# Two-layer hybrid decoder on one NeuronCore: the compressed attention branch moved from last to third of 13 attention tiles, tiles of the first 128 tokens first

## The chip, the core and the metric

The kernel runs on one NeuronCore of a Trainium2 chip. The metric is the device time of one execution in microseconds (us). The five engines of the core run their own instruction lists in order and wait for each other through semaphores: PE (TensorE, matrix products), DVE (VectorE), ACT (ScalarE), POOL (GpSimd) and SP (SyncE, which here only issues transfers).

## What is computed

The reference applies two layers to x of 256 tokens by 1024 values. The first half of a layer, cut to what matters here:

```python
proj = x @ w_in[i]                       # short convolution b, c, h; q; k, v of three branches; gates
conv_out = b_g * _causal_dwconv(c_g * h, short_conv_w[i])          # 512 wide
attn_out = _nsa(q, kc, vc, k_s, v_s, k_w, v_w, gates, ...)         # 8 heads of 64, 512 wide
mixed = _head_rmsnorm(jnp.concatenate([conv_out, attn_out], -1), head_norm_g[i])
x = _layer_norm(ALPHA * x + mixed @ w_out[i], ln1_g[i], ln1_b[i])
...
# _nsa: o_c attends to 15 compressed blocks of keys, o_s to selected keys, o_w to a window of keys
out = g[..., 0:1] * unchunk(o_c) + g[..., 1:2] * unchunk(o_s) + g[..., 2:3] * unchunk(o_w)
```

With 256 tokens the selected and the window branch both see all earlier tokens. The second half of a layer is a gated MLP with a short convolution, 2816 wide.

## The kernel before

Products are taken in float32 split into a high and a low part: `mm3` issues three matmuls (lines 1048, 1049, 1050) for one product. Weights come in units of 1 MB through three `raw` buffers: ACT writes the high part into `ring_hi` (`split_hi`, line 275), DVE the low part into `ring_lo` (`split_lo`, line 279), and the transfer of unit u+3 waits for `split_lo` of unit u. Units 15 to 18 hold `w_out`, 19 and later the MLP.

Attention goes by tiles. `att_units` lists twelve: branch (0 selected, 1 window) by token half t by key group, four tiles of t = 0 and eight of t = 1 (for t = 1 a tile holds two heads and 256 keys, for t = 0 four heads and 128 keys). The order is branch 0 with t = 0, then t = 1, then branch 1 likewise. A tile n passes through: `scores` (PE, into bank n % 2), `maxima` (DVE, lines 763 and 765), `exps` (ACT, line 456, sums through `accum_out`), `transpose_p` (PE, line 1117, into bank 6 + n % 2), `copy_pT` (DVE, line 773), `times_v` (PE, line 1130, into bank 2). When all tiles of one branch and half are in bank 2, `combine` (DVE, lines 782 to 797) scales them by gate over sum and adds them into `acc`; the first of a half writes `acc` alone. The next group may use bank 2 when `o_read` says that `combine` has read it.

The loop of PE runs over n: `scores(n + 2)`, `transpose_p(n + 1)`, pieces of the short convolution's projection (12 half pieces, `conv_unit`, `per_unit` says how many per turn), `times_v(n)`. DVE runs `maxima(n + 1)`, `copy_pT(n)` and the steps of a table `between`; ACT runs `exps(n)` and the steps of its own table. All three orders are written by hand; nothing moves them.

The compressed branch is a thirteenth tile at the end: `cmp_scores` (PE, 24 matmuls of 30 columns), a softmax on DVE and ACT written out after the loop (lines 963 to 984 and 570 to 572), `transpose_cmp`, `times_v_cmp` (line 1196) into banks 7 and 2.

The convolution's half of `mixed` goes through its own norm: `conv_square` (ACT), `mean_squares` (PE, line 1209), `copy_squares` (DVE), `conv_root_of` (POOL, lines 620 and 622), `roots_high` (ACT, line 464) and `roots_low` (DVE, line 817), `conv_roots` (PE, line 1219, spreads the roots over 64 channels each), `normalise_conv` (DVE, line 823), `mix_conv` (ACT) and `mix_conv_low` (DVE, line 826); for channel pairs 0 and 1 in turn. The heads go through `head_squares` (DVE, lines 801 and 803), a root on POOL, `scale_heads` (DVE, line 808), `heads_T` (PE, line 1239), `mix_high` (ACT, line 470) and `mix_low` (DVE, line 826).

The output product `out_product(t, c, k)` adds channel tile k (0 to 3 convolution, 4 to 7 heads) to half t and column half c. Before, k = 0 of t = 0 stands in turn 10 and k = 1 in turn 11 of the loop; the rest stands behind it. Then DVE adds the residual (`residual`, line 840), takes moments and normalises (line 857 first), t = 0 and then t = 1; PE transposes the result (line 1066) and the MLP begins with `up(0)`. The parameters of that norm are fetched by ACT (line 584) behind its last `mix_high`.

```python
per_unit = [2, 2, 2, 2, 1, 1, 1, 1, 0, 0, 0, 0]
for n in range(12):
    if n < 10:
        scores(L, n + 2)
    ...
    if n < 11:
        transpose_p(L, n + 1)
    for _ in range(per_unit[n]):
        conv_unit(L, *pieces.pop(0))
```

## Time and profile before

| what | us |
|---|---|
| three runs | 750.99, 753.57 (median), 756.83 |
| the profiled execution | 756.8 |
| its span, first to last instruction | 755.0 |
| PE busy in the span | 700.5 (93%) |
| DVE busy | 497.1 (66%) |
| ACT busy | 340.6 (45%) |
| POOL busy | 158.5 (21%) |

The granted clock of PE was 0.966 on average. The attention loop and the tail behind it take about 86 to 190 us of the span in layer 0 and 459 to 555 us in layer 1; the work of both is the same. Times in rows are us from the start of the span; a number in square brackets at a row's end is the time for which the engine stood idle just before, and what it waited for. One call of an fp32 product may show as two instructions.

### The profile page before, as it was taken

The numbers are of one execution on the slowest core, as the hardware profiler recorded it, in microseconds if no ns is written. First come the engines' busy times: TensorE is split into PE (matmuls) and PEld (weight loads), VectorE is DVE, ScalarE is ACT, GpSimd is POOL, SyncE is SP. The second block draws the span as 40 slices with busy tenths as digits, with TensorE's granted clock in tenths as the row PEclk, the third lists the DMA queues.
The fourth block names the chain that finished last, engine by engine and source line by source line (L and its number), as shares of the span: only waits on it lengthen the run. The fifth ranks groups of instructions, "written<-read, shape, count | busy, mean of one in ns | idle before, by whom it ended". The sixth has DMA issues, their size and how long they took to land.

```text
span 755.0 us, 11907 instructions
## 1 busy us (share of the span) xinstructions
PE 700.5 (93%) x4790; PEld 636.9 (84%) x4790; DVE 497.1 (66%) x697; ACT 340.6 (45%) x478; POOL 158.5 (21%) x62
## 2 busy tenths in 40 slices
PE   3999999967999999999969999998879999999994
PEld 2899998845999999999758999986669999999993
DVE  4555768486776666665683556688678765666636
ACT  4653545122555555544525534541157544555510
POOL 0000010031034444440020000102202544444301
PEclk9999999598999999999999999998989999999998
DMA  9871343121765445555524523421556655544301
GB/s 300 286 223 57 127 153 112 56 107 61 264 220 187 168 168 175 204 204 199 164 75 151 184 85 140 150 77 55 167 177 215 218 203 192 169 167 167 111 0 56
DMA packets 87099, 116.85 MB, mean 155 GB/s; under 512 B 5182, under 2 KB 73488, under 8 KB 87056
## 3 DMA queue, kind: packets, MB, share of 16 engines
q1 hardware_dynamic: 85328, 110.81, 43.9%
q10 hardware_dynamic: 1728, 5.44, 2.1%
q8 instruction: 30, 0.49, 0.3%
q14 instruction: 13, 0.11, 0.1%
HBM read 115.19 MB, written 1.05 MB: 154 GB/s over the span
## 4 chain that ended last, share of the span: by engine, by line
PE 82%; DVE 10%; POOL 2%; issue 2%; DMA 2%; ACT 0%; ACTq 0%; POOLq 0%; DVEq 0%; SPq 0%
PE bank L1048 25%; PE bank L1049 24%; PE bank L1050 24%; PE bank L1130 3%; DVE ring_lo L279 2%; PE bank L1117 2%; DVE stats L842 1%; DVE x_tok L840 1%; DMA x_tok<-in_x 1%; DVE x_tok L857 1%; DVE x_tok L860 1%; DMA raw<-in_w_in 1%; PE bank L1109 1%; POOL veps L620 1%; PE bank L1066 1%
## 5 line engine op out<-in xcount | busy, mean ns | idle before, releaser
L279 DVE TENSOR_TENSOR ring_lo<-raw,ring_hi 128x2048 fp32r<-128x2048 f32 x104 | 237.0, 2284 | 29.6 <-ACT ring_hi L275 27.4
L1048 PE MATMUL bank<-xh,ring_hi 128*128 128x256 f32 x896 | 256.3, 286 | 0.1
L1049 PE MATMUL bank<-xl,ring_hi 128*128 128x256 f32 x896 | 254.1, 284 | 0.0
L1050 PE MATMUL bank<-xh,ring_lo 128*128 128x256 f32 x896 | 254.1, 284 | 0.0
L275 ACT ACTIVATE ring_hi<-raw 128x2048 fp32r<-128x2048 f32 x104 | 198.0, 1908 | 27.7 <-DMA raw<-in_w_in 14.6
L1048 PEld LDWEIGHTS bank<-xh,ring_hi 128*128 128x128 f32 x896 | 172.6, 193 | 1.8 <-issue 0.9
L1049 PEld LDWEIGHTS bank<-xl,ring_hi 128*128 128x128 f32 x896 | 172.6, 193 | 0.8
L1050 PEld LDWEIGHTS bank<-xh,ring_lo 128*128 128x128 f32 x896 | 172.5, 193 | 0.0
L636 POOL COPY step_par<-ffn_par 128x16 f32 (+1 forms) x22 | 124.7, 5673 | 184.7 <-DVE work L873 184.7
L873 DVE SCALAR_TENSOR_TENSOR work<-bank,step_par,work 128x255 f32<-128x255 f32 (+1 forms) x176 | 72.6, 475 | 110.0 <-ACT work L486 110.0
L486 ACT ACTIVATE work<-bank,step_par 128x256 f32<-128x256 f32 x88 | 44.8, 560 | 136.4 <-PE bank L1050 115.2
L1048 PE MATMUL bank<-ring_hi,hTh 128*128 128x512 f32 (+1 forms) x240 | 87.7, 366 | 0.9 <-DVE hTl L885 0.9
L1050 PE MATMUL bank<-ring_hi,hTl 128*128 128x512 f32 (+1 forms) x240 | 87.3, 364 | 0.0
L1049 PE MATMUL bank<-ring_lo,hTh 128*128 128x512 f32 (+1 forms) x240 | 87.2, 363 | 0.0
L1048 PE MATMUL bank<-ring_hi,xh 128*128 128x512 f32 (+1 forms) x160 | 65.5, 409 | 11.8 <-DVE xl L826 7.0
L1049 PE MATMUL bank<-ring_lo,xh 128*128 128x512 f32 (+1 forms) x160 | 62.3, 389 | 0.0
L1050 PE MATMUL bank<-ring_hi,xl 128*128 128x512 f32 (+1 forms) x160 | 61.8, 386 | 0.0
L620 POOL TENSOR_SCALAR cstat<-cstat 128x8 f32<-128x8 f32 x4 | 4.4, 1112 | 267.0 <-DVE cstat L812 267.0
L1048 PEld LDWEIGHTS bank<-ring_hi,xh 128*128 128x128 f32 x160 | 32.4, 202 | 19.2 <-DVE ring_lo L279 9.3
L1048 PEld LDWEIGHTS bank<-ring_hi,hTh 128*128 128x128 f32 (+1 forms) x240 | 40.0, 167 | 8.9 <-issue 1.3
L1050 PEld LDWEIGHTS bank<-ring_hi,hTl 128*128 128x128 f32 (+1 forms) x240 | 40.0, 166 | 8.4
L1049 PEld LDWEIGHTS bank<-ring_lo,hTh 128*128 128x128 f32 (+1 forms) x240 | 40.0, 166 | 7.7
(158 smaller groups left out, 731.8 us busy)
## 6 DMA issues: line engine op xcount, KB each, us to landing
raw<-in_w_up SPq DMA_DIRECT2D x44, 1024.0 KB, 5.2
raw<-in_w_in SPq DMA_DIRECT2D x22, 1024.0 KB, 5.3
raw<-in_w_down SPq DMA_DIRECT2D x22, 1024.0 KB, 5.1
raw<-in_cmp_w SPq DMA_DIRECT2D x8, 1024.0 KB, 5.7
raw<-in_w_out SPq DMA_DIRECT2D x8, 1024.0 KB, 4.8
qkv<-in_ln_g ACTq DMA_DIRECT2D x4, 512.0 KB, 3.9
qkv<-in_ln_b ACTq DMA_DIRECT2D x4, 512.0 KB, 5.5
x_tok<-in_x ACTq DMA_DIRECT2D x2, 512.0 KB, 6.8
```

The lines of the kernel that those rows point to most:

```text
L275: nc.scalar.activation(ring_hi[slot_of(L, u)][:], raw[raw_of(L, u)][:], ACT.Copy).then_inc(hi_done, 1)
L279: eng.tensor_tensor(ring_lo[slot_of(L, u)][:], raw[raw_of(L, u)][:], ring_hi[slot_of(L, u)][:].bitcast(fp32), ALU.subtract).then_inc(split ...
L486: ins = nc.scalar.activation(ffn_y[:, odd, v, c, :], bank[4 + 2 * odd + v][:, SEQ * c:SEQ * (c + 1)], ACT.Identity, scale=step_par[:, odd, ...
L620: chain.mark(nc.gpsimd.tensor_scalar(eps_out, var, mul, eps, ALU.mult, ALU.add))
L636: nc.gpsimd.tensor_copy(step_par[:, odd].rearrange("p v c k -> p (v c k)"), ffn_par[:, bass.ds(s, 1)].rearrange("p o v c k -> p (o v c k)"))\
L840: chain.mark(V.scalar_tensor_tensor(xt, xt, ALPHA, bank[banks[t] + n][:], ALU.mult, ALU.add))
L873: ins = V.scalar_tensor_tensor(ffn_y[:, odd, v, c, back:], b[:, SEQ * c:SEQ * (c + 1) - back], step_par[:, odd, v, c, 2 - back:3 - back], ...
L1048: pe.matmul(dst, ah, bh, start=start, stop=False, **kw)
L1049: pe.matmul(dst, ah, bl, start=False, stop=False, **kw)
L1050: return pe.matmul(dst, al, bh, start=False, stop=stop, **kw)
L1117: ins = pe.transpose(bank[6 + n % 2][:, P * m:P * (m + 1)], probs[n % 2][:, P * m:P * (m + 1)], ident)
L1130: ins = pe.matmul(bank[2][:, HEAD * (NPAIR * g + h):HEAD * (NPAIR * g + h + 1)], probsT[n % 2][:, P * (kb * j + b):P * (kb * j + b + 1)], ...
```

## The change

The list of tiles is turned round: token half first, then branch, and the compressed branch is inserted as tile 2 (`CMP = 2`). Tiles 0 and 1 are branch 0 of t = 0 as before, 3 and 4 branch 1 of t = 0, 5 to 8 and 9 to 12 the two branches of t = 1. All three loops run over 13 tiles. The compressed products go to banks 2 and 3. The heads of t = 0 are then complete after turn 3, and their norm, transposes, `mix_high`, `mix_low` and four of their output products (k = 0, 1, 4, 5) stand within the loop, k = 6, 7 behind it. The roots of the first convolution pair and several `split_hi` and `split_lo` move to later turns.

```diff
+CMP = 2
+def att_tiles():
-    for br in range(2):
-        for t in range(TT):
+    for t in range(TT):
+        for br in range(2):
...
+    out.insert(CMP, None)
...
-        CMP_BANK = (7, 2)
+        CMP_BANK, HEADS_BANK = (2, 3), (3, 6)
...
+            def cmp_exp(L):
+                act.wait_ge(max_done, N_ATT * L + CMP + 1)
+                flat = probs[CMP % 2][:, 0:TT * NH * NBLK]
+                nc.scalar.activation(flat, flat, ACT.Exp, scale=SCALE).then_inc(exp_done, 1)
+
+            def heads_high(L, t):
+                act.wait_ge(mixT_done, 2 * L + t + 1)
+                for j in range(4):
+                    mix_high(4 + j, xh[:, 4 + j, P * t:P * (t + 1)], bank[HEADS_BANK[t]][:, P * j:P * (j + 1)])
...
+                between = {4: [lambda: split_hi(act, L, 15)], 5: [lambda: copy_c(L, 1)], 6: [lambda: split_hi(act, L, 16)],
+                           7: [lambda: conv_init(L, 1)], 8: [lambda: split_hi(act, L, 17)], 9: [lambda: roots_high(L, 0)],
+                           10: [lambda: mix_conv(L, 0), lambda: conv_square(L, 1)],
+                           11: [lambda: split_hi(act, L, 18), lambda: heads_high(L, 0)],
+                           12: [lambda: roots_high(L, 1), lambda: mix_conv(L, 1)]}
...
+                split_hi(act, L, 19)
                 split_hi(act, L, 20)
+                heads_high(L, 1)
...
-                for pair in range(2):
-                    conv_root_of(L, pair, chain)
-                for t in range(TT):
...
+                conv_root_of(L, 0, chain)
+                heads_root(L, 0, chain)
+                conv_root_of(L, 1, chain)
+                heads_root(L, 1, chain)
...
-                maxima(L, 2, chain)
+                cmp_softmax(L, chain)
                 copy_pT(L, 1)
                 split_lo(V, L, 13)
...
+                cmp_sums(L, chain)
...
+                between = {2: [lambda: combine(L, 0, chain), lambda: split_lo(V, L, 14)],
+                           3: [lambda: combine(L, 1, chain), lambda: combine(L, 2, chain)],
+                           4: [lambda: copy_squares(L, 0), lambda: split_lo(V, L, 15)],
+                           5: [lambda: conv_gate(L, 1), lambda: combine(L, 3, chain)],
+                           6: [lambda: head_squares(L, 0, chain), lambda: split_lo(V, L, 16)],
+                           7: [lambda: scale_heads(L, 0), lambda: conv_taps(L, 1, chain)],
+                           8: [lambda: roots_low(L, 0), lambda: split_lo(V, L, 17)],
+                           9: [lambda: conv_product(L, 1), lambda: combine(L, 4, chain), lambda: normalise_conv(L, 0)],
+                           10: [lambda: mix_conv_low(L, 0)],
+                           11: [lambda: heads_low(L, 0), lambda: split_lo(V, L, 18)],
+                           12: [lambda: copy_squares(L, 1)]}
...
                 roots_low(L, 1)
-                head_squares(L, 0, chain)
+                combine(L, 5, chain)
                 normalise_conv(L, 1)
-                combine(L, 5, chain)
+                head_squares(L, 1, chain)
                 mix_conv_low(L, 1)
-                head_squares(L, 1, chain)
                 split_lo(V, L, 19)
-                scale_heads(L, 0)
                 scale_heads(L, 1)
                 split_lo(V, L, 20)
...
+                heads_low(L, 1)
...
-                per_unit = [2, 2, 2, 2, 1, 1, 1, 1, 0, 0, 0, 0]
+                per_tile = [2, 2, 2, 1, 1, 1, 1, 1, 1, 0, 0, 0, 0]
+                out_at = {11: (0, 1), 12: (4, 5)}
+                for n in range(N_ATT):
+                    if n + 2 == CMP:
+                        cmp_scores(L)
+                    elif n + 2 < N_ATT:
                         scores(L, n + 2)
+                    if n + 1 == CMP:
+                        transpose_cmp(L)
+                    elif n + 1 < N_ATT:
                         transpose_p(L, n + 1)
...
-                    if n == 2:
+                    if n == 3:
                         mean_squares(L, 0)
-                    if n == 8:
+                    if n == 9:
                         conv_roots(L, 0)
+                    if n == 10:
+                        heads_T(L, 0)
+                    for k in out_at.get(n, ()):
+                        out_k(L, 0, k)
+                    if n == CMP:
+                        times_v_cmp(L)
+                    else:
+                        times_v(L, n)
                 mean_squares(L, 1)
+                for k in (6, 7):
+                    out_k(L, 0, k)
+                pe.wait_ge(exp_done, N_ATT * (L + 1))
                 conv_roots(L, 1)
+                for k in (0, 1):
+                    out_k(L, 1, k)
                 for k in (2, 3):
+                    ins = out_k(L, 0, k)
+                ins.then_inc(y1_done, 1)
+                for k in (2, 3):
+                    out_k(L, 1, k)
                 heads_T(L, 1)
```

The bodies of `cmp_softmax` and `cmp_sums` are the softmax that stood behind the loop of DVE; `heads_low` is the loop of four `mix_low` for one half; `out_k` is the two products (c = 0, 1) of one k.

On PE, at the end of the loop (the names are PSUM banks and operands: `kcTh` and `kcTl` the compressed keys, `probs` a tile's probabilities, `probsT` their transposes, `work` the heads, `ring` with `xh` or `xl` the output product), before:

```order
704 L1109 MATMUL bank<-cmask_b,ident_b 128x2x128
705 L1117 MATMUL bank<-cst,probs 128x128 x4
706 L1130 MATMUL bank<-qkv,probsT 128x64 x4
707 L1048 MATMUL bank<-ring_hi,xh 128x512
708 L1049 MATMUL bank<-ring_lo,xh 128x512
709 L1050 MATMUL bank<-ring_hi,xl 128x512
710 L1048 MATMUL bank<-ring_hi,xh 128x512
711 L1049 MATMUL bank<-ring_lo,xh 128x512
712 L1050 MATMUL bank<-ring_hi,xl 128x512
713 L1048 MATMUL bank<-kcTh,qTh 128x30
```

Now, from the last tile's scores:

```order
730 L1143 MATMUL bank<-cmask_b,ident_b 128x2x128
731 L1151 MATMUL bank<-cst,probs 128x128 x4
732 L1280 MATMUL bank<-cst,work 128x128 x4
733 L1169 MATMUL bank<-qkv,probsT 128x64 x4
734 L1151 MATMUL bank<-cst,probs 128x128 x4
735 L1082 MATMUL bank<-ring_hi,xh 128x512
736 L1083 MATMUL bank<-ring_lo,xh 128x512
737 L1084 MATMUL bank<-ring_hi,xl 128x512
```

The output product stood between the last scores but one tile's values and the next transposes; now the heads' transposes (732) stand in turn 10, and the last tile's transposes (734) come before the first output product (735).

On DVE, from the maxima of the last tile (tile 11 before, 12 now) on (`smax`, `nmax` maxima, `hTl` the roots' low part, `cmax` and `rsum` the compressed softmax), before:

```order
102 L763 TENSOR_REDUCE smax<-bank 128x2
103 L765 TENSOR_SCALAR nmax<-smax 128x2
104 L773 COPY probsT<-bank 128x512
105 L279 TENSOR_TENSOR ring_lo<-raw,ring_hi 128x2048
106 L773 COPY probsT<-bank 128x512
107 L969 TENSOR_TENSOR probs<-bank,cst 128x120 x2
108 L973 TENSOR_REDUCE cmax<-probs 128x16
109 L975 TENSOR_TENSOR probs<-probs,cmax 128x240
110 L978 TENSOR_REDUCE rsum<-probs 128x4x2 x2
111 L983 TENSOR_TENSOR probs<-probs,cst 128x120 x2
112 L812 COPY cstat<-bank 128x8
```

Now:

```order
119 L792 TENSOR_REDUCE smax<-bank 128x2
120 L794 TENSOR_SCALAR nmax<-smax 128x2
121 L802 COPY probsT<-bank 128x512
122 L882 SCALAR_TENSOR_TENSOR xl<-bank,par,xh 128x128 x4
123 L297 TENSOR_TENSOR ring_lo<-raw,ring_hi 128x2048
124 L802 COPY probsT<-bank 128x512
125 L868 COPY cstat<-bank 128x8
126 L873 TENSOR_TENSOR hTl<-croot,hTh 128x512
```

The compressed softmax has left this place, and the low part of the first half's heads (122) has come into it.

On ACT, at the same place (`probs,rsum` a tile's exponentials, `conv_sq` the convolution's squares, `hTh` the roots, `xh` the operands of the output product), before:

```order
57 L470 ACTIVATE xh<-conv_o,par 128x256 x2
58 L456 ACTIVATE probs,rsum<-bank,nmax 128x256 x2
59 L436 ACTIVATE conv_sq<-conv_o 128x512
60 L456 ACTIVATE probs,rsum<-bank,nmax 128x256 x2
61 L275 ACTIVATE ring_hi<-raw 128x2048
62 L572 ACTIVATE probs<-probs 128x240
```

Now:

```order
56 L498 ACTIVATE xh<-conv_o,par 128x256 x2
57 L454 ACTIVATE conv_sq<-conv_o 128x512
58 L474 ACTIVATE probs,rsum<-bank,nmax 128x256 x2
59 L293 ACTIVATE ring_hi<-raw 128x2048
60 L498 ACTIVATE xh<-bank,par 128x128 x4
61 L474 ACTIVATE probs,rsum<-bank,nmax 128x256 x2
62 L492 ACTIVATE hTh<-croot 128x512
```

The exponentials of the last two tiles (58, 61) now stand behind the operands of the convolution (56, 57) and of the heads (60).

## Rows read from the trace of the kernel before

**Rows 1.** Page, part 1: busy us (share of the span) x instructions.

```profile
PE 700.5 (93%) x4790; PEld 636.9 (84%) x4790; DVE 497.1 (66%) x697; ACT 340.6 (45%) x478; POOL 158.5 (21%) x62
```

**Rows 2.** Windows, layer 0: PE, PEld, DVE, ACT, POOL busy, PE clock, DMA, GB/s.

```profile
130.00:136.00 6.00, 5.37 (x20) 4.65 (x20) 5.22 (x8) 4.17 (x10) 0.00 (x0) 0.55 0.00 0
136.00:142.00 6.00, 6.00 (x31) 6.00 (x29) 0.00 (x0) 0.00 (x0) 0.00 (x0) 0.50 0.57 175
142.00:148.00 6.00, 6.00 (x26) 5.42 (x25) 2.82 (x9) 0.40 (x1) 0.00 (x0) 0.52 0.00 0
```

**Rows 3.** Timeline (start, us, engine), both layers: tile 11's transposes, first MLP product.

```profile
130.77 1.12 PE L1117 MATMUL bank<-cst,probs 128*128 128x128 f32 x4 [0.63 <-ACT probs L456]
189.97 0.55 PE L1048 MATMUL bank<-xh,ring_hi 128*128 128x256 f32 x1
503.56 0.66 PE L1117 MATMUL bank<-cst,probs 128*128 128x128 f32 x4 [0.63 <-ACT probs L456]
555.23 0.55 PE L1048 MATMUL bank<-xh,ring_hi 128*128 128x256 f32 x1
```

**Rows 4.** Timeline, PE in the tail of layer 1: waits for operands.

```profile
524.80 0.47 PE L1048 MATMUL bank<-ring_hi,xh 128*128 128x512 f32 x1 [1.58 <-DVE xl L826]
...
529.23 0.66 PE L1239 MATMUL bank<-cst,work 128*128 128x128 f32 x4 [1.45 <-DVE work L808]
...
534.00 0.47 PE L1048 MATMUL bank<-ring_hi,xh 128*128 128x512 f32 x1 [1.90 <-DVE xl L826]
```

**Rows 5.** Timeline, layer 1: one turn of the loop on PE and DVE.

```profile
490.62 0.38 PE L1048 MATMUL bank<-kTh,qTh 64*128 64x256 f32 x1
...
491.65 0.60 PE L1117 MATMUL bank<-cst,probs 128*128 128x128 f32 x4
492.00 0.36 PE L1048 MATMUL bank<-xh,ring_hi 128*128 128x256 f32 x1
...
493.51 1.00 PE L1130 MATMUL bank<-qkv,probsT 128*128 128x64 f32 x8
493.61 0.68 DVE L763 TENSOR_REDUCE smax<-bank 128x2 f32<-128x512 f32 x1
...
495.01 0.68 DVE L817 TENSOR_TENSOR hTl<-croot,hTh 128x512 fp32r<-128x512 f32 x1
...
495.60 0.66 PE L1117 MATMUL bank<-cst,probs 128*128 128x128 f32 x4
```

**Rows 6.** Timeline, tail of layer 1: steps of DVE, and POOL beside one.

```profile
522.40 0.16 DVE L782 TENSOR_TENSOR coef<-rsum,egate 128x8 f32<-128x8 f32 x1
...
524.17 0.87 DVE L826 SCALAR_TENSOR_TENSOR xl<-conv_o,par,xh 128x256 fp32r<-128x256 f32 x2
...
526.29 2.28 DVE L279 TENSOR_TENSOR ring_lo<-raw,ring_hi 128x2048 fp32r<-128x2048 f32 x1
526.57 2.06 POOL L620 TENSOR_SCALAR mstat<-mstat 128x8 f32<-128x8 f32 x1 [2.99 <-DVE mstat L803]
```

**Rows 7.** Timeline, PE, layer 1: output product, compressed scores, mean squares, compressed products, roots.

```profile
504.86 0.48 PE L1048 MATMUL bank<-ring_hi,xh 128*128 128x512 f32 x1
...
506.34 0.18 PE L1048 MATMUL bank<-kcTh,qTh 128*128 128x30 f32 x1
...
508.94 0.66 PE L1117 MATMUL bank<-cst,probs 128*128 128x128 f32 x4
...
514.15 1.01 PE L1209 MATMUL bank<-cst,conv_sq 128*128 128x2 f32 x8
...
519.90 1.02 PE L1196 MATMUL bank<-stage,probsT 120*128 120x512 f32 x2
520.36 0.62 PE L1219 MATMUL bank<-ident_r,hTh 128*128 128x128 f32 x1
```

**Rows 8.** Timeline, layer 1: the first norm begins; page, part 6: its parameters.

```profile
542.98 0.75 DVE L857 SCALAR_TENSOR_TENSOR x_tok<-x_tok,mv,qkv 128x512 f32<-128x512 f32 x1
...
qkv<-in_ln_b ACTq DMA_DIRECT2D x4, 512.0 KB, 5.5
```

More of the change, by code:

```diff
@@ new lines, in cmp_sums @@
+            def cmp_sums(L, chain):
+                dve.wait_ge(exp_done, N_ATT * L + CMP + 1)
+                sc = probs[CMP % 2][:, 0:TT * NH * NBLK].rearrange("p (t h c) -> p t h c", t=TT, h=NH)
+                for t in range(TT):
+                    ins = V.tensor_reduce(rsum[:, 2, t].rearrange("p (g i) -> p i g", g=NG),
+                                          sc[:, t].rearrange("p (i g) c -> p i g c", g=NG), AX.X, ALU.add)
+                chain.mark(ins)
+                chain.wait()
+                for t in range(TT):
+                    ins = V.tensor_tensor(sc[:, t], sc[:, t], bcast(cst[:, C_M01 + NBLK * t:C_M01 + NBLK * (t + 1)], 1,
+                                                                    [P, NH, NBLK]), ALU.mult)
+                ins.then_inc(cmp_p, 1)
@@ L828, in mix_conv_low, with heads_low @@
             def mix_conv_low(L, pair):
-                for j in (2 * pair, 2 * pair + 1):
-                    dve.wait_ge(mix_hi, 12 * L + j + 1)
+                for m in range(2):
+                    j = 2 * pair + m
+                    dve.wait_ge(mix_hi, 12 * L + MIX_AT[j, 0] + 1)
                     mix_low(j, xl[:, j, :], xh[:, j, :], conv_o[:, j, :])
+            def heads_low(L, t):
+                dve.wait_ge(mix_hi, 12 * L + MIX_AT[4, t] + 4)
+                for j in range(4):
+                    tok = slice(P * t, P * (t + 1))
+                    mix_low(4 + j, xl[:, 4 + j, tok], xh[:, 4 + j, tok], bank[HEADS_BANK[t]][:, P * j:P * (j + 1)])
             def residual(L, which, t, n, banks, chain):
@@ L980, in _ @@
-                chain.mark(ins)
-                chain.wait()
-                for t in range(TT):
-                    ins = V.tensor_tensor(sc[:, t], sc[:, t], bcast(cst[:, C_M01 + NBLK * t:C_M01 + NBLK * (t + 1)], 1,
-                                                                    [P, NH, NBLK]), ALU.mult)
-                ins.then_inc(cmp_p, 1)
-                copy_squares(L, 1)
-                copy_pT(L, 12)
-                combine(L, 3, chain)
-                combine(L, 4, chain)
```

194 lines of the change are left out of this document (80 added, 114 removed).

## The prediction

> **What bounds the kernel now.** I read the page first: PE is busy for 93% of the span, DVE for 66%, ACT for 45% [rows 1]. A time can only fall where PE waits or runs at its lower clock, so I next read windows of the granted clock, then PE's waits in the stretch that the change touches, then single turns of the loop. In layer 0 the clock is 0.50 to 0.55 (1.2 of 2.4 GHz) from 130 to 148 us while PE shows as busy [rows 2]. It fell where tile 11's transposes had waited 0.63 us, after turns without wide products. Layer 1 has the same wait of 0.63 and keeps its clock there [rows 3]. That is dear: from this point to the first MLP product layer 0 takes 189.97 - 130.77 = 59.2 us, layer 1 takes 555.23 - 503.56 = 51.7; 7.5 us apart with the same work. The waits of PE in the tail of layer 1 are 1.58, 1.45 and 1.90 [rows 4] and 0.63 ahead of them [rows 3]: 5.6 us a layer that more work in front could fill. Within the loop up to tile 10 PE hardly waits: in the turn shown, scores take 1.03, transposes 0.35, a half piece of the convolution 1.51, the values 1.00, without a gap [rows 5].
>
> **The change part by part,** on the times of layer 1. All work stays; its place moves.
>
> *Head of the loop.* Compressed scores take 2.60 [rows 7] where a tile's scores of 1.03 stood, and the two compressed products, 1.02 in their row [rows 7] and 0.9 with overlap, where a tile's values of 1.00 stood. Their softmax on DVE and ACT, out of sight of PE now, lies beside convolution pieces (two of 1.5 in each of turns 0 to 2), so I cost it at nothing; if that cover went it would be some 2 us of DVE. PE is the bound up to turn 5. To the end of turn 5, now 490.62 [rows 5], it gets 1.6 and 0.8 more by these, and one half piece (1.5) less, which stands in turn 8: 491.5.
>
> *Turns 6 to 11.* DVE needs 1.40 per tile for maxima and copy [rows 5], 1.77 per `combine`, 2.12 for `head_squares` and two `mix_low` of 0.87 together, so 1.3 for the squares, and 2.28 per `split_lo` [rows 6]; other 512-wide steps take 0.7 [rows 5], and four taps 1.7 (an estimate, twice the pair of 0.87). What the diff gives each turn:
> turn 6: 1.40 + 1.3 + 2.28 = 5.0;
> turn 7: 1.40 + 0.7 + 1.7, and a wait of 0.8 for POOL's root of the heads, 4.6;
> turn 8: 1.40 + 0.7 + 2.28, and a wait of 1.2, because `roots_low` now needs `roots_high`, which ACT runs behind tile 9's exponentials: 5.5;
> turn 9: 1.40 + 0.7 + 1.77 + 0.7 = 4.6;
> turn 10: 1.40 + 0.87 = 2.3.
> The 1.2 is 2.0 from a tile's maxima to the end of its exponentials [rows 5] and some 0.6 for `roots_high`, less the 1.40 that DVE has to do meanwhile. That is 22.0. PE needs 1.03 + 0.35 + 1.51 + 1.00 = 3.9 in each of turns 6 to 8, 3.3 in turn 9 (roots of 0.9 for the piece) and 2.8 in turn 10: 17.8. So DVE becomes the bound here. POOL's 0.8 is from the row in which its first step took 2.06 and ended with a `split_lo` that had begun 0.28 before it [rows 6]; the same pair now stands in turn 6, and the power behind it takes, by my estimate, as long again. At best that wait is 0.
>
> Times: DVE's first `combine` of the compressed branch waits for its product, at 478.3 by the same additions; then 3.1 for the rest of it and the next, turn 4 (1.40 + 0.1 + 2.28) and turn 5 (1.40 + 0.7 + 1.77) put the maxima of tile 7 at 489.2. Those of tile 8 come at 494.2, the next at 498.8, 504.3, 508.9 and 511.2 (tile 12). From maxima to transposes takes 495.60 - 493.61 = 2.0 [rows 5]; for tiles 11 and 12 it is more, for ACT first runs `mix_conv` and `conv_square`, then a `split_hi` and `heads_high`, ahead of their exponentials: 511.3 and 515.2. PE reaches these transposes, from 491.5 on with its turns, at 496.4, 500.3, 504.8, 509.7 and 513.05: waits of 0, 0.5, 1.5, 1.6 and 2.15, together 5.8. Behind PE's wait in turn 11 stand the first two k of the output product, ready to run, since its list is in order and has the transposes first.
>
> *To the heads of t = 1.* One k costs 506.34 - 504.86 = 1.48 [rows 7]. From 515.55: two k, values, two k, values, 7.9, to 523.5; then `mean_squares`. From there to `conv_roots` takes 6.2 now [rows 7], with two `combine` of DVE and low clock in it; they are gone, and I take 5 (between 4.5 and 6.2): 528.5, of which k = 6, 7 cover 3.0 and 1.2 is a wait. Then roots 0.9 and six k, 8.9: 538.4. Now `heads_T` to the first product of the heads takes 534.00 - 529.23 = 4.8 for two halves [rows 4]; for one I take 2.3. That product begins at 540.7, now 534.00: 6.7 later, for the five more k (7.4 us) ahead of it fill next to no wait on balance; behind it 24 matmuls of the output product are left, 5.5 us.
>
> *To the MLP.* DVE ends the last `mix_low` at 541.4; residual and moments are five steps, 3.2, so the norm could begin at 544.6. Its parameters are fetched behind ACT's last `mix_high`, at 540.3 and 540.65, and land 5.5 later [rows 8]: 546.1. This is a new wait of 1.6 that is hidden now; it is worth 0.8, for the root (0.8 later now) is then ready. From the norm to the MLP takes 555.23 - 542.98 = 12.25 [rows 3, 8]: 546.2 + 12.25 - 0.8 = 557.6, against 555.2. At full clock a layer becomes **2.4 us longer**; with POOL and parameters at their best it is 0.8, with the root chain at 6.2 it is 3.6.
>
> *Queues.* The transfers of units 18 to 22 wait for `split_lo` 15 to 19 and are issued up to 10 us later; each is split 10 us or more after that, against 5 us of transfer, so nothing. POOL's order follows the new order of its inputs.
>
> *Clock.* From 502.7 (last convolution piece) to 515.6 PE has only narrow products, and waits 5.2 us in it. Layer 0 lost its clock after less than half of that, with 0.63 of waiting [rows 2, 3]; layer 1 did not, so neither is certain. I take half clock from about 506 until the output products are half done, in both layers. PE's work from there, 8.3 us with the products, grows by 6.8; 3.8 of it fills the waits of 1.6 and 2.15: **3.0 us**. The bounds are 0 (clock held) and 7.5, what the fall cost layer 0.
> The Trainium skill (page "TensorE: Matmul & The Clock Gate", Part 1) makes idleness of PE what lowers its clock, and activity what restores it. By that the clock would hold through turns with short waits, and the sum would be the first rival's. The row speaks against taking it so simply: PE was busy for 5.37 of 6 us in the window where the clock fell.
>
> **Sum.** Layer 1: 2.4 + 3.0 = +5.4. Layer 0: the same less the 7.5 that it now loses, -2.1. Together +3.3 on the profiled execution's 756.8 us (its span is 755.0): **760.1 us**. That execution was as slow as the slowest of the three runs; their median is 753.57, against which the forecast is 0.9% longer. A change within 1% of the median, 746.0 to 761.1, is about what a measurement of this kernel can't tell from none.
>
> **The rivals.**
> *The clock holds* in both layers: 756.8 + 2.4 + 2.4 - 7.5 = 754.1. For it: layer 1 kept its clock through narrow turns once. Against it: the waits are now three times as long. Chance 0.22. This is the case that the skill's page would give.
> *PE covers everything, faster:* the waits of 5.8 and 1.2 vanish, and the clock holds: 754.1 - 2 x 7.0 = 740.1. For it: DVE is busy only 66% of the span [rows 1], and 5.6 us of waits are there to be filled. Against it: DVE's 22.0 against PE's 17.8 in turns 6 to 10. It needs DVE steps that overlap by 4 us more than these rows do. Chance 0.08.
> *Half clock at the head of the loop too, slower:* the compressed scores are 24 products of 30 columns, and in layer 0 they ran wholly within the low stretch [rows 2]. Now they stand where PE is the bound. If the clock falls there before the two convolution pieces and the transposes of turn 0 (3.4 us), these take 3.4 longer and nothing absorbs it: 760.1 + 2 x 3.4 = 766.9. It decides from one such fall per layer. For it: few columns for 2.6 us; against it: wide products right before and behind. Chance 0.18.
> That the change does not do what it says I leave out: the orders show it.
>
> **How the numbers follow.** The forecast has 0.47, the rest, 0.05, is for what I have not seen. Its own range is 756 to 764 (2.4 by 0.8 to 3.6 in each layer, the clock's 3.0 by a few us). For 8 in 10 I go from 748, some way from the held clock towards the fast case, to 768, just past the slow one. Faster by over 1%: 0.09, the fast case and a little. Slower: 0.18 from the slow case, and about 0.4 of the forecast's 0.47 lies above 761.1, 0.19: 0.37. Within 1%: 0.54.
>
> **What would show it.** Right: DVE without gaps from turn 6 to 10 but for `scale_heads` and `roots_low`; PE waiting for exponentials by 1 to 2 us at tiles 10, 11 and 12; DVE idle for 5 us or more ahead of `copy_squares` of the second pair; the norm's first step ending a wait for its parameters; the first MLP product later against the loop's head than now in layer 1 (555.2 on this scale). Wrong: PE without waits in the late turns, a first product of the heads of t = 1 before 534 on this scale, or a clock of 1.00 throughout with a time below 750.

## The result: 1.3% slower, and the profile after

The changed kernel took 763.72 us in the median of four executions (759.66 to 765.11), the kernel before 752.28 in four beside it (750.75 to 756.83). The ratio is 1.0133, 95% interval 1.0071 to 1.0195. A ratio is estimated over executions of both kernels beside each other and is not the quotient of the medians; in the experiments it leaves out, as disturbed, the executions of before over 1.5% above its fastest (15 of 58; with them the ratios of the means would be 0.1 to 0.6 points lower). The forecast of 760.1 is 3.6 us under the median, which lies within the forecast's own range of 756 to 764; "within 1%", the likeliest of the three outcomes, did not come about. The profiled execution after took 765.11 us (span 763.2) against 756.8 (span 755.0) before: 8.2 us of span are to be found.

The page shows the same work and next to the same share of PE [rows 1]:

```profile
PE 701.6 (92%) x4790; PEld 636.6 (83%) x4790; DVE 497.2 (65%) x697; ACT 339.3 (44%) x478; POOL 159.8 (21%) x62
```

I cut both spans at two marks: the transposes of the second hidden block, which stand ahead of the loop, and the first MLP product. All that the change touches lies between them; I call it the stage. The first mark before, then the rows after that answer to [rows 3, 4, 7, 8], in timelines (start, us, engine, line, operation, wait in brackets):

```profile
85.74 0.28 PE L1151 MATMUL bank<-cst,hid 30*128 30x30 f32 x2 [0.37 <-ACT hid L443]
...
458.51 0.28 PE L1151 MATMUL bank<-cst,hid 30*128 30x30 f32 x2
```

```profile
86.85 0.28 PE L1190 MATMUL bank<-cst,hid 30*128 30x30 f32 x2 [0.59 <-ACT hid L461]
...
178.44 0.75 DVE L920 SCALAR_TENSOR_TENSOR x_tok<-x_tok,mv,qkv 128x512 f32<-128x512 f32 x1 [2.50 <-DMA qkv<-in_ln_b]
...
190.98 0.56 PE L1082 MATMUL bank<-xh,ring_hi 128*128 128x256 f32 x1
...
461.96 0.28 PE L1190 MATMUL bank<-cst,hid 30*128 30x30 f32 x2
...
492.82 0.68 DVE L792 TENSOR_REDUCE smax<-bank 128x2 f32<-128x512 f32 x1
...
499.64 0.69 DVE L864 TENSOR_TENSOR work<-work,mroot 128x512 f32<-128x512 f32 x1 [0.41 <-POOL mroot L647]
...
504.45 0.69 DVE L873 TENSOR_TENSOR hTl<-croot,hTh 128x512 fp32r<-128x512 f32 x1 [1.01 <-ACT hTh L492]
...
509.26 0.66 PE L1151 MATMUL bank<-cst,probs 128*128 128x128 f32 x4 [1.27 <-ACT probs L474]
...
513.82 0.68 DVE L792 TENSOR_REDUCE smax<-bank 128x2 f32<-128x512 f32 x1
...
514.13 0.66 PE L1151 MATMUL bank<-cst,probs 128*128 128x128 f32 x4 [1.36 <-ACT probs L474]
...
517.88 0.66 PE L1151 MATMUL bank<-cst,probs 128*128 128x128 f32 x4 [1.81 <-ACT probs L474]
...
527.19 1.00 PE L1248 MATMUL bank<-cst,conv_sq 128*128 128x2 f32 x8
...
528.24 0.17 DVE L868 COPY cstat<-bank 128x8 f32<-128x8 f32 x1 [7.37 <-PE bank L1248]
...
532.04 0.30 PE L1258 MATMUL bank<-ident_r,hTh 128*128 128x128 f32 x1 [0.96 <-DVE hTl L873]
...
543.90 0.50 PE L1082 MATMUL bank<-ring_hi,xh 128*128 128x512 f32 x1 [1.62 <-DVE xl L882]
...
550.00 0.75 DVE L920 SCALAR_TENSOR_TENSOR x_tok<-x_tok,mv,qkv 128x512 f32<-128x512 f32 x1 [2.37 <-DMA qkv<-in_ln_b]
...
551.59 0.66 PE L1100 MATMUL bank<-cst,x_tok 128*128 128x128 f32 x4 [2.60 <-DVE x_tok L923]
...
562.53 0.55 PE L1082 MATMUL bank<-xh,ring_hi 128*128 128x256 f32 x1
```

| stretch | before | after | difference |
|---|---|---|---|
| start to the first mark, layer 0 (same code) | 85.74 | 86.85 | +1.1 |
| stage, layer 0 | 104.23 | 104.13 | -0.1 |
| from there to the mark of layer 1 (same code) | 268.54 | 270.98 | +2.4 |
| stage, layer 1 | 96.72 | 100.57 | +3.9 |
| the rest (same code) | 199.8 | 200.7 | +0.9 |

In this pair the stages account for 3.8 of the 8.2 us; 4.4 arise where the code is the same. Most of the +2.4 is PE's clock at the head of layer 1, where PE comes out of a wait at half clock and this time stayed there longer. Windows (length; busy us of PE, PEld, DVE, ACT, POOL; PE's clock, DMA share, GB/s), of before and then of after:

```profile
88.00:94.00 6.00, 6.00 (x50) 5.66 (x49) 5.17 (x8) 2.83 (x5) 0.00 (x0) 1.00 0.12 24
...
389.00:401.00 12.00, 10.62 (x44) 8.74 (x45) 8.40 (x8) 3.85 (x5) 0.13 (x1) 0.86 0.56 175
...
456.00:462.00 6.00, 5.88 (x50) 5.35 (x49) 3.05 (x12) 2.23 (x4) 0.00 (x0) 1.00 0.47 175
...
508.00:514.00 6.00, 6.00 (x35) 5.53 (x35) 2.86 (x10) 0.50 (x2) 0.00 (x0) 0.72 0.55 178
514.00:520.00 6.00, 5.48 (x22) 3.86 (x22) 4.46 (x11) 2.43 (x2) 1.84 (x2) 0.72 0.00 0
```

```profile
88.00:94.00 6.00, 6.00 (x33) 6.00 (x33) 3.87 (x12) 0.66 (x2) 0.00 (x0) 0.54 0.00 0
...
94.00:100.00 6.00, 6.00 (x45) 5.65 (x44) 2.81 (x7) 0.00 (x0) 0.00 (x0) 0.89 0.47 178
...
142.00:148.00 6.00, 4.81 (x23) 4.41 (x24) 4.42 (x8) 3.83 (x10) 0.00 (x0) 0.59 0.00 0
...
148.00:154.00 6.00, 6.00 (x28) 4.92 (x26) 0.88 (x2) 0.00 (x0) 0.00 (x0) 0.84 0.52 175
...
389.00:401.00 12.00, 8.50 (x28) 6.80 (x29) 7.43 (x9) 2.83 (x5) 1.71 (x2) 0.72 0.40 126
...
514.00:520.00 6.00, 4.06 (x25) 3.58 (x26) 4.42 (x8) 3.82 (x10) 0.00 (x0) 0.88 0.00 0
...
520.00:526.00 6.00, 6.00 (x28) 4.99 (x27) 0.87 (x2) 0.00 (x0) 0.00 (x0) 0.83 0.53 178
```

From 389 to 401 us the clock was 0.86 before, 0.72 after, 1.7 us of full clock in these 12 (0.50 is the lower level, 1.2 of 2.4 GHz; what lies between is a window with both). Another part does not belong to unchanged code at all: the half clock that begins behind the first norm, within the stage, runs past the stage's end, and longer now. In the 10 us behind the first MLP product the clock was 0.89 and 0.90 before (layers 0 and 1), 0.83 and 0.81 after, which is 0.6 us of the +2.4 and the whole +0.9 of the last row. So about 1.5 of the 4.4 us hang on the stage.

The first two rows after are the loop's head in layer 0: the clock fell to 0.54 while PE shows as busy for 6.00 of 6 us, right behind the compressed scores and a wait of 0.59 ahead of them. Before, it was 1.00 there in both layers (88 to 94, 456 to 462). The other rows are the late turns: 142 to 154 and 514 to 526 after, which answer to [rows 2], and 508 to 520 before. These last show what the prediction did not look at: layer 1 of before had half clock there too, 0.72 in two windows against 0.88 and 0.83 after.

What the timeline after shows besides: PE waits for exponentials by 1.27, 1.36 and 1.81 us at tiles 10 to 12 of layer 1; DVE stands idle for 7.37 us ahead of the second copy_squares; and the norm's first step ends a wait of 2.50 or 2.37 us for its parameters. The chain that ended last shows the transfer behind that:

```profile
171.09 7.33 DMA qkv<-in_ln_b
```

### The profile page after: what moved, and what is told of

Same layout as the page of the kernel before. It is cut to its first block, busy times and chain, and to the rows that moved or that the text cites. A ratio compares the mean times of both kernels' runs of the same rounds, so it can differ in the third digit from the quotient of the medians.

```text
span 763.2 us, 11911 instructions
## 1 busy us (share of the span) xinstructions
PE 701.6 (92%) x4790; PEld 636.6 (83%) x4790; DVE 497.2 (65%) x697; ACT 339.3 (44%) x478; POOL 159.8 (21%) x62
## 4 chain that ended last, share of the span: by engine, by line
PE 77%; DVE 11%; DMA 4%; issue 3%; POOL 2%; ACT 2%; ACTq 0%; POOLq 0%; DVEq 0%; SPq 0%
PE bank L1082 24%; PE bank L1083 24%; PE bank L1084 23%; DMA qkv<-in_ln_b 2%; DVE ring_lo L297 2%; DVE x_tok L920 1%; PE bank L1169 1%; DMA x_tok<-in_x 1%; DVE stats L905 1%; PE bank L1100 1%; DVE x_tok L923 1%; DMA raw<-in_w_in 1%; DVE x_tok L903 1%; PE bank L1151 1%; ACT probs L474 1%
## 5 line engine op out<-in xcount | busy, mean ns | idle before, releaser
L666 POOL COPY step_par<-ffn_par 128x16 f32 (+1 forms) x22 | 127.4, 5795 | 186.2 <-DVE work L936 186.2
L474 ACT ACTIVATE probs<-bank,nmax 128x128 f32<-128x128 f32 (+1 forms) x64 | 26.2, 418 | 56.2 <-DVE nmax L794 56.2
```

The costliest lines, as they stand in the source:

```text
L474: ins = nc.scalar.activation(probs[n % 2][:, keys * j:keys * (j + 1)], bank[n % 2][:, keys * j:keys * (j + 1)], ACT.Exp, bias=nmax[:, n % ...
L666: nc.gpsimd.tensor_copy(step_par[:, odd].rearrange("p v c k -> p (v c k)"), ffn_par[:, bass.ds(s, 1)].rearrange("p o v c k -> p (o v c k)"))\
```

## The experiments

Each is read by four numbers: the time from the first mark to the first roots (it holds the loop's head), the stage, the median, and the ratio to before on the same chip. Without a fall of the clock at the loop's head the first is 47.7 us; falls show as 49.2 (+1.5) or 50.8 (+3.1), and nothing in between. "Less falls" is the stage without these. The two profiles of the kernel after differ by up to 0.4 us in it, those of `tail` and `tail_again`, which are also one kernel, by 1.4: a smaller difference between two single profiles shows nothing. Expectations that name the first compressed score count from 0.2 us behind the mark. The diffs are condensed to the steps that move.

| kernel | mark to roots, layers 0 / 1 | stage, 0 / 1 | less falls, 0 / 1 | median us | ratio (95%) |
|---|---|---|---|---|---|
| after | 50.8 / 47.7 | 104.1 / 100.6 | 101.0 / 100.6 | 763.7 | 1.013 (1.007 to 1.020) |
| after_again | 50.8 / 49.2 | 103.8 / 102.5 | 100.7 / 101.0 | 761.7 | 1.011 (1.003 to 1.019) |
| early_params | 47.7 / 47.7 | 96.8 / 98.7 | 96.8 / 98.7 | 756.1 | 1.006 (1.002 to 1.011) |
| order_pe | 50.8 / 49.2 | 98.5 / 98.8 | 95.4 / 97.3 | 754.3 | 1.005 (1.002 to 1.009) |
| both | 50.8 / 50.7 | 96.2 / 98.8 | 93.1 / 95.8 | 752.0 | 0.997 (0.993 to 1.002) |
| out_none | 47.7 / 50.7 | 102.4 / 105.6 | 102.4 / 102.6 | 766.8 | 1.018 (1.010 to 1.026) |
| filler | 50.8 / 49.2 | 102.0 / 100.3 | 98.9 / 98.8 | 759.9 | 1.014 (1.005 to 1.023) |
| cmp_spread | 47.8 / 47.7 | 100.1 / 101.0 | 100.1 / 101.0 | 759.8 | 1.013 (1.003 to 1.022) |
| dve_light | 48.9 / 47.3 | 101.9 / 102.1 | 98.8 / 100.6 | 757.9 | 1.010 (1.006 to 1.014) |
| tail | 47.7 / 49.2 | 90.0 / 90.2 | 90.0 / 88.7 | 738.3 | 0.984 (0.974 to 0.993) |
| tail_again | 47.7 / 47.7 | 91.4 / 90.1 | 91.4 / 90.1 | 738.6 | 0.985 (0.978 to 0.991) |
| tail_spread | 47.8 / 49.2 | 90.1 / 91.6 | 90.1 / 90.1 | 739.9 | 0.986 (0.980 to 0.992) |
| tail_filler | 50.8 / 47.7 | 91.8 / 89.1 | 88.7 / 89.1 | 738.9 | 0.982 (0.977 to 0.988) |

(In dve_light all of mark to roots is 1.9 shorter, so its 48.9 and 47.3 hold falls of 3.1 and 1.5.)

**The parameters' transfer.** In ACT's steps:

```diff
-    12: [roots_high(L, 1), mix_conv(L, 1)]}
+    12: [ln_params(L), roots_high(L, 1), mix_conv(L, 1)]}
 ...
     heads_high(L, 1)
-    act.wait_ge(pv_done, ...); act.wait_ge(rope_done, ...)
-    for a, w in enumerate((ln1_g, ln1_b)): act.dma_start(...)
```

> The transfer of the first norm's parameters, which ACT issues behind its last mix_high, moves to the head of ACT's work of turn 12, some 30 us earlier. Theory: the waits of 2.50 us (layer 0, 178.44) and about as much (layer 1, 550.00) that the norm's first step has for it vanish, the norm then waits for its root or for the residual, 0.1 to 0.8 us: 1.7 to 2.4 us less per layer, 3.4 to 4.8 us in all against the kernel after. Rival: something else ends as late (root, residual, half clock of PE): within 1 us.

The norm's first step has no wait now; its second waits 0.79 for POOL's root (timeline of layer 1):

```profile
540.02 0.75 DVE L922 SCALAR_TENSOR_TENSOR x_tok<-x_tok,mv,qkv 128x512 f32<-128x512 f32 x1
...
541.57 0.75 DVE L925 SCALAR_TENSOR_TENSOR x_tok<-x_tok,rstd,qkv 128x512 f32<-128x512 f32 x1 [0.79 <-POOL rstd L649]
...
552.64 0.55 PE L1084 MATMUL bank<-xh,ring_hi 128*128 128x256 f32 x1
```

Layer 1 is 1.9 us shorter, as expected; the clock fell at the loop's head in neither kernel there. Layer 0 gained 4.2 less falls; by more than the wait, and its late turns had the clock in another pattern, so I go by layer 1. The median fell by 5.6 to 7.6 us (against the two of the kernel after), more than the 3.4 to 4.8 expected. The theory stands; the wait was worth 1.9 us in layer 1, and the same edit on top of the next one (`both` against `order_pe`) 2.3 and 1.5.

**The order of PE's list.**

```diff
 # turn 11
-    transpose_p(L, 12)
-    out_k(L, 0, 0); out_k(L, 0, 1)
+    out_k(L, 0, 0); out_k(L, 0, 1)
+    transpose_p(L, 12)
 # turn 12
+    mean_squares(L, 1)
     out_k(L, 0, 4); out_k(L, 0, 5); times_v(L, 12)
-    mean_squares(L, 1)
```

> PE's list alone is changed: turn 11's two output k of the first 128 tokens stand ahead of the transposes of tile 12 instead of behind them, and the second mean_squares stands ahead of turn 12's output products. Theory (PE's waits in the late turns are lost time, since ready work stands behind the waiting transposes): the waits of 1.05 (layer 0) and 1.81 (layer 1) at tile 12 and of 0.96 at the second roots vanish: 1.5 to 2 us less per layer, 3 to 4 in all. Rival: PE only runs ahead of DVE there and waits later (conv roots, heads of the second 128 tokens): within 1 us.

Tile 12's transposes no longer wait, and DVE's wait ahead of copy_squares is 0.99 (timeline, layer 1):

```profile
513.85 0.60 PE L1151 MATMUL bank<-cst,probs 128*128 128x128 f32 x4
...
516.17 0.17 DVE L868 COPY cstat<-bank 128x8 f32<-128x8 f32 x1 [0.99 <-PE bank L1248]
...
540.25 0.75 DVE L920 SCALAR_TENSOR_TENSOR x_tok<-x_tok,mv,qkv 128x512 f32<-128x512 f32 x1 [2.66 <-DMA qkv<-in_ln_b]
```

Less falls, layer 1 is 3.3 us shorter, layer 0 5.6 (there the clock also held through the late turns). The theory holds at a higher price than the expected 1.5 to 2: the wait for parameters is still in these figures (2.66), and DVE's chain to the last heads starts earlier too. How the gain divides between the two moves, of the products and of `mean_squares`, was not run.

> The early transfer of the norm's parameters and the new order of PE's list (turn 11's products ahead of the transposes, second mean_squares at the head of turn 12) together. Theory (the two are independent losses on the path to the MLP): in layer 1, from the first compressed score to the first MLP product, 100.36 us in the kernel after fell to 98.47 with the first and 98.59 with the second (this one with a clock of 0.72 for 6 us at the loop's head); together 96.4 to 97, and a median 8 to 10 us under the control. Rival: with the products earlier the root of the norm or the residual is the next thing late, and only one of the two gains is left: 98 to 98.5, 5 to 6 us under the control.

Less falls, 93.1 and 95.8: 7.9 and 4.8 under after, and 9.7 us in the median under the control. For layer 1, 96.4 to 97 were expected; 98.8 came, outside that range, with a fall of 3.0 in it, and 95.8 without. The two gains nearly add up (1.9 and 3.3 alone, 4.8 together in layer 1), so the two losses are next to independent. With both mended, the changed kernel is level with before (0.997).

**The control,** the kernel after once more:

> The kernel after, unchanged, as the control beside which the three other runs of this batch are read: 1.0 to 1.7% slower than before, by the first measurement. If PE's clock under the compressed scores falls by chance (it fell in layer 0 alone in the first trace), it falls in another pattern here.

The same +1.1%; the head's falls came in another pattern, 3.1 and 1.5.

**The products behind the loop.**

```diff
-    out_at = {11: (0, 1), 12: (4, 5)}
+    out_at = {}
 ...
     mean_squares(L, 1)
-    for k in (6, 7):
+    for k in (0, 1, 4, 5, 6, 7):
         out_k(L, 0, k)
```

> The part of the change that puts output products of the first 128 tokens among the later tiles is undone: k = 0, 1, 4 and 5 stand with 6 and 7 behind the loop and behind the second mean_squares. Theory (the products bought nothing, since they stand behind waiting transposes and ahead of mean_squares, which starts DVE's chain to the last heads): DVE's wait of 7.4 to 7.7 us ahead of the second copy_squares falls to 2 us or less, the second heads' products begin as early or earlier, and the time is within 2 us of the control or up to 4 below it. Rival (they fill PE's waits, as the change means them to): the six products' 5.8 us now stand bare behind the loop, 3 to 5 us per layer, 6 to 10 in all above the control.

My theory fell. DVE's wait ahead of copy_squares did fall, to 3.67 us in both layers, but the next wait took its place: normalise_conv waits 5.32 us (5.14 in layer 1) for the roots, which stand behind six k on PE. In layer 0, without wide products, the clock stayed at 0.50 (timeline and windows):

```profile
148.93 0.17 DVE L868 COPY cstat<-bank 128x8 f32<-128x8 f32 x1 [3.67 <-PE bank L1248]
...
159.68 0.69 DVE L879 TENSOR_TENSOR conv_o<-conv_o,bank 128x512 f32<-128x512 f32 x1 [5.32 <-PE bank L1258]
```

```profile
136.00:142.00 6.00, 5.53 (x24) 4.82 (x23) 4.11 (x11) 5.74 (x16) 0.00 (x0) 0.50 0.00 0
...
142.00:148.00 6.00, 5.40 (x25) 5.22 (x25) 3.26 (x4) 0.21 (x2) 0.00 (x0) 0.50 0.35 111
```

Less falls, a layer is 1.4 to 2.0 us longer than after, and the median 5.1 above the control, short of the rival's 6 to 10. So the products among the late tiles were of some use, part of it perhaps through the clock; by `order_pe`, what they cost lay in where they stood relative to the transposes and mean_squares.

**Dummy products in the late turns.**

```diff
+    for _ in range({9: 5, 10: 5, 11: 8}.get(n, 0)):
+        pe.matmul(bank[4][:], ident_r[:], wh[:, 0, 0:512], start=True, stop=True)
     transpose_p(L, n + 1)
```

> Dummy 512-column products (18 per layer: 5, 5 and 8) stand ahead of the transposes in turns 9, 10 and 11, into a free PSUM bank; nothing of the computation changes. Theory (half clock in the late turns costs some 3 us a layer, as forecast): the granted clock stays at 1.00 from 142 to 154 us in layer 0 and from 514 to 526 in layer 1, and the time falls by 2 to 3 us per layer, 4 to 6 in all. Rival 1 (PE waits for DVE there anyway): the clock holds and the time is the same within 1 us. Rival 2 (the dummies of 0.23 us each are not hidden in the waits): up to 4 us per layer longer.

```profile
142.00:148.00 6.00, 5.80 (x36) 4.92 (x36) 4.43 (x8) 3.91 (x11) 0.00 (x0) 1.00 0.00 0
...
148.00:154.00 6.00, 6.00 (x38) 5.24 (x36) 0.96 (x2) 0.00 (x0) 0.00 (x0) 1.00 0.55 178
...
514.00:520.00 6.00, 6.00 (x33) 4.89 (x32) 3.92 (x6) 0.97 (x5) 0.00 (x0) 1.00 0.21 68
...
520.00:526.00 6.00, 6.00 (x36) 5.21 (x35) 0.17 (x1) 0.00 (x0) 1.71 (x2) 1.00 0.32 110
```

The clock held, and less falls both layers are shorter, by 2.1 and 1.8 (of the 1.8, 0.6 came only behind the norm, from there to the MLP). So the late half clock cost about 2 us a layer in this profile, net of the dummies. The median, 759.9 against 763.7 and 761.7, and the ratio, 1.014 against 1.013 and 1.011, do not tell the two kernels apart.

**Narrow products spread out.**

```diff
-    for t in range(TT):
-        for h in range(NPAIR): (three products of 30 columns)
+    for t in range(TT):
+        conv_unit(..., beside=[three products of head h behind k = h])
```

> The compressed scores' 24 products of 30 columns no longer stand in a row: each head's three stand behind one k of turn 0's convolution pieces, and the compressed transposes behind turn 1's pieces. Theory (in layer 0 these narrow products in a row pull the clock down at 88 us, worth 3.4 us by the forecast's slower rival): the window 88 to 95 has a clock of 1.00 (0.54 in the kernel after), layer 0 gets 3 us shorter, layer 1, where the clock did not fall, stays within 0.5. Rival 1: the fall comes from PE's wait of 0.59 ahead of these products, and the clock falls again: within 1 us. Rival 2: the compressed softmax begins 2 us later and delays DVE's chain in both layers: 1 to 2 us longer per layer.

No fall at the head in either layer of this profile (first fence), and no price beyond the scatter (0.4 us in layer 1). But the same edit in the faster version below did have one, at about 455 us in layer 1, behind a tile's values and scores (second fence, that kernel):

```profile
88.00:94.00 6.00, 6.00 (x53) 5.87 (x51) 2.50 (x9) 0.40 (x1) 0.00 (x0) 1.00 0.01 3
```

```profile
454.00:460.00 6.00, 6.00 (x39) 5.90 (x39) 3.72 (x10) 1.51 (x8) 0.00 (x0) 0.72 0.55 175
```

> The version with the reordered end of the attention stage, with the compressed scores' products spread among the convolution pieces besides. Theory (products of 30 columns in a row pull the clock down at the loop's head, in some executions and not in others; a fall costs 1.5 or 3.1 us from the first compressed score to the first roots, 47.5 us without one): 47 to 47.5 us in both layers of the profiled execution, and a median 1 to 3 us under the version without the spread, with less scatter. Rival (falls are as frequent with the spread; two layers without one were luck): 48.5 or 50.5 us in one of the layers, medians within 1 us.

Falls: 14 in 22 layers with the products in a row, 1 in 4 spread. The rival of luck isn't excluded, and the median is no lower (739.9 against 738.6). The profile of before has no fall there in its two layers; at 14 in 22, two layers without one would come by chance about once in eight times (an estimate from these counts). So that the fall belongs to the changed kernel's loop is likely and not shown, and that the 30-column products cause it stays open.

**Less work for DVE in the late turns.** 

```diff
-    V.tensor_tensor(ring_lo[:], raw[:], ring_hi[:], SUBTRACT)                       # units 16, 17
+    V.tensor_tensor(ring_lo[:, 0:256], raw[:, 0:256], ring_hi[:, 0:256], SUBTRACT)
```

> DVE's split_lo of units 16 and 17 in turns 6 and 8 writes only the first 256 of 2048 columns, so the low parts of two output weights are left out in seven eighths; all else as in the kernel after. Theory (DVE, 21.0 us from the maxima of tile 7 to those of tile 12 against PE's 17.8, is the bound of the late turns): the two shortened steps take some 4 us out of DVE, a part of it comes back as a longer wait for POOL's root ahead of scale_heads; the stretch falls to 17.8 to 19, PE's waits for exponentials at tiles 10 and 11 (1.27 and 1.36) fall under 0.5, and a layer gets 1.5 to 3 us shorter, 3 to 6 in all. Rival (the waits are the latency from maxima to transposes, some 2 us, whatever DVE has to do): the waits stay above 1 us and the time within 1.5 us of the kernel after.

Maxima of tile 7 and of tile 12, and the late windows, in layer 1:

```profile
489.57 0.68 DVE L797 TENSOR_REDUCE smax<-bank 128x2 f32<-128x512 f32 x1
...
508.47 0.68 DVE L797 TENSOR_REDUCE smax<-bank 128x2 f32<-128x512 f32 x1
```

```profile
508.00:514.00 6.00, 4.67 (x21) 4.48 (x22) 4.05 (x10) 4.59 (x13) 0.00 (x0) 0.53 0.00 1
...
514.00:520.00 6.00, 6.00 (x23) 4.85 (x22) 1.89 (x2) 0.00 (x0) 0.00 (x0) 0.61 0.54 176
```

The stretch between these maxima fell from 21.0 (492.82 to 513.82 after) to 18.9 us, and mark to roots by 1.9 in both layers: DVE was the bound. PE's wait at tile 10 vanished; at tiles 11 and 12 1.14 and 0.55 are left, where under 0.5 was expected at tile 11. Less falls, layer 0 is 2.2 us shorter, but in layer 1 the stage kept none of it: PE came to half clock there, 0.53 and 0.61 against 0.88 and 0.83 in the late windows after. The median is 3.8 to 5.8 under the two of the unchanged kernel.

**A reordered end of the stage.** Early parameters and early products as above, and

```diff
 # PE, turn 12 and behind the loop
+    mean_squares(L, 1); times_v(L, 12)
     out_k(L, 0, 4); out_k(L, 0, 5); out_k(L, 0, 6); out_k(L, 0, 7); conv_roots(L, 1)
     out_k(L, 1, 0); out_k(L, 1, 1)
+    heads_T(L, 1)
     out_k(L, 0, 2); out_k(L, 0, 3); out_k(L, 1, 2); out_k(L, 1, 3)
-    heads_T(L, 1)
 # ACT, turn 12
+    split_hi(19); split_hi(20)
     roots_high(L, 1); ln_params(L); mix_conv(L, 1)
 # DVE, behind tile 12's copy
+    split_lo(19)
     copy_squares(L, 1)
-    roots_low(L, 1); combine(L, 5); normalise_conv(L, 1); head_squares(L, 1); mix_conv_low(L, 1)
-    split_lo(19); scale_heads(L, 1); split_lo(20); heads_low(L, 1)
+    combine(L, 5); head_squares(L, 1); roots_low(L, 1); split_lo(20)
+    normalise_conv(L, 1); scale_heads(L, 1); mix_conv_low(L, 1); heads_low(L, 1)
```

> A version aimed at beating both kernels: early parameters; turn 11's products ahead of the transposes; the second mean_squares and tile 12's values ahead of k = 4 and 5; the splits of units 19 and 20 into the gaps that ACT and DVE have in turn 12; the last combine and head_squares ahead of the roots; the heads' transposes of the second 128 tokens two k earlier in PE's list, with their low parts ahead of the first residual. Theory (the end of the attention stage is a chain through DVE that starts with mean_squares, not a lack of PE): PE has no wait between the loop and its last output product, the wait of 1.62 at the second heads is gone, and from the first compressed score to the first MLP product a layer takes 88 to 92 us instead of 100.4: 16 to 24 us under the control in all, 1 to 2% under before. Rival: the DVE steps moved ahead (split of 19, combine, head_squares) make the roots late and PE waits for these instead: 95 to 97 us, 6 to 10 under the control.

```profile
515.46 0.66 PE L1280 MATMUL bank<-cst,work 128*128 128x128 f32 x4 [0.23 <-DVE work L865]
...
532.46 0.66 PE L1100 MATMUL bank<-cst,x_tok 128*128 128x128 f32 x4 [4.47 <-DVE x_tok L924]
...
534.68 0.56 PE L1082 MATMUL bank<-xh,ring_hi 128*128 128x256 f32 x1
```

From the loop to the end of the output products PE has no wait over 0.3 us (the longest, 0.23, is shown); the wait of 4.47 behind them, for the second norm, is as before. The stage takes 88.7 to 90.0 us less falls, 11 to 12 us less per layer than after, in the range expected. The kernel beats both: 738.29 us, 0.984 of before.

> The version with the reordered end of the attention stage once more, on the same chip as the one with the spread: 1.2 to 2% under before, 47.5 to 50.6 us from the first compressed score to the first roots in each layer, 88 to 93 us from that score to the first MLP product.

It came again: 738.63 us, ratio 0.985.

> The version with the reordered end of the attention stage, and five dummy 512-column products ahead of the transposes in each of turns 9 and 10 besides. Theory (in that version PE has no waits from turn 11 on, so half clock there is no longer hidden behind DVE): the clock stays at 1.00 from the first roots to the last output product (0.50 to 0.88 for some 12 us without the dummies), and from the first compressed score to the first MLP product a layer takes 87.5 to 88.5 us where the clock holds at the loop's head, against 89.85 and 91.17: 2 to 5 us less in all, a median of 734 to 737. Rival (the dummies push the transposes and tile 11's exponentials back by as much as the clock gives): 89 to 91 us, a median of 738 to 740.

```profile
136.00:142.00 6.00, 5.79 (x37) 4.46 (x35) 5.86 (x14) 3.29 (x12) 0.00 (x0) 1.00 0.54 175
...
502.00:508.00 6.00, 6.00 (x45) 5.46 (x43) 4.46 (x8) 6.00 (x11) 0.00 (x0) 1.00 0.01 3
```

The clock held through the late turns, and the stage of layer 1 took 89.1, 1.0 less than in tail_again, which had no fall there either, but above the 87.5 to 88.5 expected and within the scatter; the clock fell at the loop's head of layer 0, and the median is that of the rival: no measurable gain.

## Why the prediction was right in its steps and short in its sum

Layer 1, on the scale of before (3.45 us subtracted, the distance of the first marks):

| step of the prediction | forecast | measured |
|---|---|---|
| maxima of tile 7 | 489.2 | 489.4 |
| maxima of tile 12 | 511.2 | 510.4 |
| waits at tiles 10, 11, 12 | 1.5, 1.6, 2.15 | 1.27, 1.36, 1.81 |
| second mean_squares | 523.5 | 523.7 |
| second roots | 528.5 | 528.6 |
| first product of the second heads | 540.7 | 540.5 |
| norm | 546.2 | 546.6 |
| first MLP product, clock's term included | 560.6 | 559.1 |

- **DVE as the bound of turns 6 to 10:** right, and shown by dve_light. Its total was 21.0 instead of 22.0: POOL's root cost 0.41 instead of 0.8, roots_low 1.01 instead of 1.2, and the steps themselves were 0.4 shorter. (The heads of t = 0 are complete after PE's turn 4 and DVE's `combine` in turn 5, as the prediction's times have it, not after turn 3.)
- **Ready products behind PE's waiting transposes:** right, and priced too low as a loss. The forecast named them and let the wait stand; order_pe shows that moving them, with mean_squares, was worth 3.3 us in layer 1.
- **The new wait for the norm's parameters:** right in place, mis-sized. I put 0.8 for it, from a landing of 5.5 us [rows 8]; the transfer landed 7.33 us after its issue in layer 0 (7.21 in layer 1), and early_params gave 1.9 back.
- **The clock's 3.0 in the late turns:** mis-sized. The dummies gave 2.1 and 1.8 back. In layer 1 it was no new cost at all: I took layer 1 of before for one that kept its clock, but its windows from 508 to 520 are at 0.72, lower than the 0.88 and 0.83 after. The table shows it: with that stretch in it, the norm came at 546.6, where I had 546.2 at full clock. More half clock came behind the norm's wait, where PE stood idle for 2.60 us (551.59 after): from the norm to the MLP the mean clock was 0.81 before and 0.61 after, and this took 12.53 us instead of the 11.45 of my working, in which the root's wait of 0.8 was to fall away. It did fall away; in its place DVE waited 1.16 for PE's products, at half clock then.
- **Layer 1 in sum:** +3.9 against +5.4. **Layer 0:** -0.1 against -2.1, and this with a fall of 3.1 at the head; without it -3.2, near what the 7.5 us of half clock that went and the 3.9 of layer 1 give (-3.6). So the forecast's own part was +0.7 where I had +3.3: 2.6 too much. 1.5 of that is layer 1: the clock's 3.0, which did not come ahead of the norm, less 0.4 up to the norm and 1.1 behind it.
- **The slower rival,** half clock at the head, forecast at 3.4 us a fall and a chance of 0.18, was underrated. Falls cost 3.1 or 1.5 and came in 14 of 22 layers; in the profiled execution in layer 0. It and the forecast are no alternatives, as I had set them: its price comes on top. This step was wrong.
- **What no step held:** the 4.4 us outside the stages: some 1.5 are the half clock that runs past the stage's end, 1.7 the clock at the head of layer 1, and the 1.1 ahead of the first mark stays unexplained. I took the profiled execution of before as one like others; how much of this is chance is in the last section.
- **Luck in the number:** between the two profiled executions the forecast was +3.3 and +8.3 came. Its own part was 2.6 too high, and the fall at the head (3.1) and the 4.4 went the other way; that 760.1 lies 3.6 us from the median owes something to this.

The rule that idleness of PE lowers its clock (the Trainium skill, page "TensorE: Matmul & The Clock Gate", Part 1) fits the late turns, where products in place of idleness held it at 1.00 (they also put wide products among narrow ones, which `filler` does not tell apart). At the loop's head idleness does not show: PE stood as busy for 6.00 of 6 us in the window at 0.54, behind a wait of 0.59.

Where the expected gain went: PE's 5.6 us of waits in the tail of before were to be filled. They were in part (1.58, 1.45 and 1.90 [rows 4] became 0.96 and 1.62), and came back as waits for DVE in the late turns (1.27, 1.36 and 1.81), for the parameters (1.9) and as half clock behind the norm and at the loop's head.

## What to carry to other kernels

Work that is to fill a wait must stand ahead of the waiting instruction in its engine's list, and behind the short step that starts another engine's long chain: with mean_squares and two products moved by a few places and the parameters fetched earlier, the same change went from 1.3% slower to level with before, and with steps of DVE, ACT and PE at the end of the stage reordered too, to 1.6% faster. When work moves forward, look at what it uncovers at the end: a transfer that was hidden, issued late by habit, became the last thing to arrive. And count the steps of the engine that gets the same work in fewer turns, not its share of the span: DVE was busy for 65% of it and still the bound of the late turns.
